# Residual tiles of the last unit: whole tiles loaded ahead, each row tile finished behind its own column block

### Which function is being tuned?

```python
def hybrid_layer(x, ...):                       # two layers, x: (4, 2048, 2048) float32
    h = rms_norm(x, pre_w)
    proj = h @ w_in
    za, zb, zc, zd, gate = jnp.split(proj, SPLITS, axis=-1)
    ya = rwkv7_mixer(...)                       # recurrent, the other three are local
    yb = swa_sink_attention(zb, sinks)
    yc = pool_mixer(zc, pool_w, pool_scale)
    yd = spatial_gating(zd, sgu_norm_w, sgu_w, sgu_b)
    y = jnp.concatenate([ya, yb, yc, yd], axis=-1) * jax.nn.silu(gate)
    return x + rms_norm(y @ w_out, post_w)      # the change lies in this line
```

### What was edited?

For the last unit alone, each residual row tile is loaded whole (128 x 2048 float32, 1 MB) into a buffer of its own, all four issued as the last projection begins: two lie in the hidden-state buffer of the unit before, one in `xt`, one in `xr`. The two "fo" steps of a row tile come behind that tile's product of the last column block, instead of behind all four, and they load nothing. The other units keep their order.

```diff
         for i in range(4):
             for h in range(2):
-                put(pos[u, "O3", 3] + 1 + 3 * (2 * i + h), "fo", u, i, h)
+                put(pos[u, "O3", i] + 1 + h if u == NU - 1 else pos[u, "O3", 3] + 1 + 3 * (2 * i + h), "fo", u, i, h)
...
+    def last_tile(i):
+
+        if i < 2:
+            return hT[(NU - 2) % 2][:].rearrange("p k t -> p (k t)").bitcast(F32)[:, i * 2048:(i + 1) * 2048]
+        return xt[:, :] if i == 2 else xr[:].rearrange("p h t -> p (h t)")
+
+    def res_half(u, i, h):
+        return last_tile(i)[:, h * 1024:(h + 1) * 1024] if u == FULLS[-1] else xr[:, h, :]
...
-        q.wait_ge(d_xr[h], ("x", u, i, h))
-        e.scalar_tensor_tensor(out=xr[:, h, :], in0=obuf(n)[:, i, h * 1024:(h + 1) * 1024], scalar=sm[:, 59:60], in1=xr[:, h, :], op0=ALU.mult, op1=ALU.add)\
+        if u == FULLS[-1]:
+            q.wait_ge(d_x0[i], ("x", u, i))
+        else:
+            q.wait_ge(d_xr[h], ("x", u, i, h))
+        xh = res_half(u, i, h)
+        e.scalar_tensor_tensor(out=xh, in0=obuf(n)[:, i, h * 1024:(h + 1) * 1024], scalar=sm[:, 59:60], in1=xh, op0=ALU.mult, op1=ALU.add)\
             .then_inc(*v_out.hit(("fo", u, i, h)))
...
-            if (m, c, h) == (2, 0, 0):
+            if (m, c, h) == (2, 0, 0) and n < NU:
                 res_load(q, u, 0)
                 res_load(q, u, 1)
+            if (m, c, h) == (0, 0, 0) and n == NU:
+                for i in range(4):
+                    last_load(q, u, i)
...
+    def last_load(q, u, i):
+        l, b, full = UNITS[u]
+        if i < 2:
+            q.wait_ge(v_out, ("fo", PEND[u], 3, 1))
+        elif i == 2:
+            q.wait_ge(a_nrm, (u, 3, "xn", 1))
+        q.e.dma_start(out=last_tile(i), in_=(x1_d if l else x_d)[b * TB + i * 128:b * TB + (i + 1) * 128, :]).then_inc(*d_x0[i].hit(("x", u, i)))
...
-        e.dma_start(out=(out_d if l else x1_d)[r0 + i * 128:r0 + (i + 1) * 128, h * 1024:(h + 1) * 1024], in_=xr[:, h, :])\
+        e.dma_start(out=(out_d if l else x1_d)[r0 + i * 128:r0 + (i + 1) * 128, h * 1024:(h + 1) * 1024], in_=res_half(u, i, h))\
             .then_inc(*d_o[h].hit(("o", u, i, h)))
         m = 2 * i + h + 1
-        if 2 <= m < 8:
+        if 2 <= m < 8 and u != FULLS[-1]:
             res_load(q, u, m)
```

### What does the profiler show before the change?

One profiled execution on the slowest core, in us unless ns is written; L12 is line 12 of the kernel. 1 busy time (PEld: TensorE's weight loads), 2 busy tenths in 40 slices (PEclk: granted clock), 3 DMA queues, 4 the chain that ended last, 5 costly groups with the idle time before them and its releaser, 6 DMA issues.

```text
span 2505.0 us, 56054 instructions; the slowest of 8 cores (2449.4 to 2505.0 us)
## 1 busy us (share of the span) xinstructions
PE 1962.5 (78%) x22208; PEld 977.1 (39%) x22208; DVE 1170.5 (47%) x1934; ACT 978.9 (39%) x1643; POOL 424.3 (17%) x686
## 2 busy tenths in 40 slices
PE   3779877587887886776899588848996998899892
PEld 1335433243443343333444244524542454354341
DVE  2345535344363444353544456455445564654432
ACT  3454335122363422366422444364234445432420
POOL 1211123000222100211200221121011212300210
PEclk9899988888998998898899889869998999899996
DMA  8787779978557667645587742232345322245243
GB/s 198 169 185 174 103 143 181 146 183 180 177 158 151 160 161 186 194 131 180 148 179 194 194 156 86 98 132 102 119 144 168 144 83 105 110 149 195 106 167 118
DMA packets 45328, 379.33 MB, mean 151 GB/s; under 512 B 5136, under 2 KB 5392, under 8 KB 22160
## 3 DMA queue, kind: packets, MB, share of 16 engines
q1 hardware_dynamic: 39024, 298.42, 34.8%
q0 software_dynamic: 6048, 77.34, 21.3%
HBM read 413.75 MB, written 91.23 MB: 202 GB/s over the span
## 4 chain that ended last, share of the span: by engine, by line
PE 51%; DMA 17%; ACT 11%; issue 9%; DVE 9%; POOL 2%; another core or an unknown queue 0%; SPq 0%; DVEq 0%; ACTq 0%; POOLq 0%
PE dense L558 23%; PE dense L553 12%; PE solve L579 7%; DMA sb_xr<-x 4%; PE comm L579 3%; DMA sb_xt<-x 2%; DMA sb_wbuf<-wsc_in 2%; PE dense L555 2%; DMA sb_wbuf<-w_in_p 2%; DMA sb_xr<-x_scratch 2%; DMA sb_wbuf<-wsc_out 1%; DVE sb_xr L1195 1%; POOL sb_tab L1341 1%; DMA sb_rk<-x 1%; DVE sb_tp L1022 1%
## 5 line engine op out<-in xcount | busy, mean ns | idle before, releaser
L558 PE MATMUL dense<-sb_hT,sb_wbuf 128*128 128x512 bf16 (+1 forms) x4464 | 1084.4, 392 | 161.3 <-DVE sb_yT L1000 48.5
L558 PEld LDWEIGHTS dense<-sb_hT,sb_wbuf 128*128 128x128 bf16 x4464 | 416.5, 101 | 665.1 <-issue 275.7
L553 PE MATMUL dense<-sb_wbuf,sb_yT 128*128 128x512 bf16 x1536 | 376.2, 394 | 41.0 <-DVE sb_rk L996 9.5
L553 PEld LDWEIGHTS dense<-sb_wbuf,sb_yT 128*128 128x128 bf16 x1536 | 142.2, 100 | 209.5 <-issue 65.8
L1057 DVE TENSOR_TENSOR sb_TT<-solve,sb_TT 128x512 bf16<-128x512 f32 x160 | 109.9, 687 | 171.4 <-PE solve L579 171.2
L1046 DVE TENSOR_TENSOR sb_PR<-solve,sb_cb 128x512 bf16<-128x512 f32 x256 | 162.9, 680 | 36.2 <-PE solve L579 35.8
L846 ACT ACTIVATE sb_aob<-dense 128x512 bf16<-128x512 f32 x96 | 57.3, 597 | 280.4 <-DVE sb_hT L1006 280.4
L1306 POOL TENSOR_TENSOR sb_Hf<-sb_hs,sb_sC 128x256 f32<-128x256 f32 x64 | 43.6, 682 | 576.3 <-DVE sb_hs L1071 576.3
L1006 DVE TENSOR_TENSOR sb_hT<-dense,sb_pw 128x512 bf16<-128x512 f32 x96 | 66.3, 690 | 159.9 <-PE dense L553 148.9
L889 ACT CAST sb_PR<-solve 128x512 bf16<-128x512 f32 x128 | 74.9, 585 | 167.0 <-PE solve L579 166.8
L996 DVE SCALAR_TENSOR_TENSOR sb_rk<-dense,sb_pcol,sb_shb 128x512 f32<-128x512 f32 x56 | 42.0, 750 | 204.8 <-ACT sb_shb L815 202.7
(11 more groups left out here) (177 smaller groups left out, 2976.3 us busy)
## 6 DMA issues: line engine op xcount, KB each, us to landing
sb_wbuf<-wsc_in SPq DMA_DIRECT2D x41, 2048.0 KB, 9.6
sb_wbuf<-wsc_in SPq DMA_DIRECT2D x35, 1536.0 KB, 8.1
sb_wbuf<-wsc_out SPq DMA_DIRECT2D x24, 2048.0 KB, 9.3
wsc_in<-w_in_p POOLq DMA_DIRECT2D x13, 2048.0 KB, 25.5
sb_wbuf<-w_in_p POOLq DMA_DIRECT2D x8, 2048.0 KB, 18.9
wsc_out<-w_out_p POOLq DMA_DIRECT2D x8, 2048.0 KB, 23.3
sb_xr<-x SPq DMA_DIRECT2D x32, 512.0 KB, 7.3
x_scratch<-sb_xr SPq DMA_DIRECT2D x32, 512.0 KB, 3.7
```

The costliest lines, as they stand in the source:

```text
L553: mm = e.matmul(P[:, :], lhsT=yT[:, k, c * 128:(c + 1) * 128], rhs=wt[:, k, :], start=s_, stop=t_)
L558: mm = e.matmul(P[:, 0:m], lhsT=wt[:, k, c * 128:(c + 1) * 128], rhs=hh[:, k, 512 - m:512], start=s_, stop=t_)
```

### How fast was the old version?

| what | value |
|---|---|
| time, median of 3 runs | 2505.78 us (2503.53 to 2520.62) |
| span of the profiled execution, slowest core | 2505.0 us |
| spans of the cores | 2449.4 to 2505.0 us |
| TensorE busy | 1962.5 us (78%) |
| VectorE busy | 1170.5 us (47%) |
| ScalarE busy | 978.9 us (39%) |
| chain that ended last | TensorE 51%, DMA 17%, ScalarE 11% |
| of it, transfers into `xr` from the first layer's result | 2% |
| from 2380 us to 2505 us, VectorE's L1195 waiting for these transfers | 29.0 us, 6 times |

### What was expected?

Residual store-load waits bound the epilogue; without them VectorE: from 2449.07, four tiles 18.0 us plus about 0.8 us reach 2467.9, the store 2470.8, 34.2 us before 2505.0. From 2505.8 that gives 2471.6; predicted 2471.5 us, range 2463 to 2482.

### Faster or slower?

New time over old: 0.986, so faster.

The changed kernel takes 2473.12 us (median of 4 runs, 2460.99 to 2480.48) against 2510.26 us for the kernel before in the same comparison: ratio 0.986, 95% interval 0.9824 to 0.9895. The profiled execution has a span of 2478.9 us; its slowest core is core 6, where the kernel before had core 5.

A forecast was written before the change was run, and what follows sets the result against it.

The forecast's parts named there:

- What bounds the end: After the last matmul: half tiles wait for residual transfers behind stores, eight multiply-adds about 6 us apart, 45.7 us of epilogue.
- What held each load: In the epilogue: each residual load may only start once the store before it has emptied the same buffer half.
- What comes in its place: Last block's closing steps: VectorE becomes the pace, 4.5 us per row tile against 3.45 us of TensorE per block.
- The terms inside that sum: VectorE per row tile: eviction 0.69 us, then 1.32 us of sums and power, then 2.48 us for two multiply-adds.
- 1.32 + 0.8: Before the first multiply-add: 1.32 us for sums and GpSimd's power, about 0.8 us more for ScalarE's first square.
- The last store and its issue: Behind the last multiply-add: one store takes 2.68 us, with its issue moving the end from 2467.9 to 2470.8.
- The price: 4 MB more queued behind the second block's weights: 14 us at 305 GB/s, ending near 2420, at most a short stall.
- The feared case: Loads at half rate: third block waits some 14 us, TensorE's last two blocks at half clock, about 2514 us; chance 0.02.

### Why was the prediction right, and which terms were off?

The main cause of the gain is that the last unit's residual loads are no longer issued one by one between its multiply-adds. In the kernel before, six of the eight half row tiles were loaded only after the multiply-add and the store of an earlier half, and VectorE stood 29.0 us waiting for those loads in the last 45 us, with TensorE done. With the four loads issued ahead and the order of the closing steps left as it was, the closing stretch (first post-norm load of the last projection to the last instruction, median of eight cores) fell from 107.6 to 80.2 us. Starting the closing steps behind each tile's own block, without the loads, gave 99.9 us; both together 72.6 us. Putting back two of the six hand-overs (store issued, then the next half loaded, between two multiply-adds), with order and bytes unchanged, cost 9.2 us, close to two sixths of the 27.4 us that the loads alone gave.

Point by point:

- What bounds the end. The prediction held that behind the last matmul only the chain of store, load and multiply-add sets the time, about 6 us a half. The chain of the changed kernel holds no transfer between the last matmuls and the last multiply-add, and 35.0 us of the closing stretch are gone; 34.2 us were forecast. For the whole, 2471.5 us were forecast and 2473.12 measured; as the runs of the changed kernel lie up to 19.5 us apart, a match this close is in part luck.
- What held each load. Here the prediction had the mechanism wrong: it let each load wait for the store that empties its place. In the kernel before this held for the first of the six loads alone (store issued at 2462.80, load at 2465.54). The other five were issued 0.42 us behind the store of the half before, which lies in the other place, because the kernel puts each load behind that half's multiply-add; stores landed within 2.8 us, so the places of these five had been free for 3.6 to 4.4 us. The forecast did not suffer, as it took away all six waits, whatever their reason. But it follows that the same two half buffers, with each load issued as soon as its place is free, would have kept part of the gain. Where a load did wait for its store, 7.9 us passed from the multiply-add of one half to that of the next half in the same place (8.5 us in the kernel with the closing steps moved alone); otherwise it was 12.6 us, two halves of 6.3 us. If all went at the former pace, the last multiply-add would start some 12 to 14 us earlier than at 2500.73 us; that is an estimate from these rows, and no run tried it.
- What comes in its place. VectorE was to be the pace, at 4.5 us a tile, as eviction, sums, power and two multiply-adds take longer than the 3.45 us in which TensorE makes a product. It is the pace; the last multiply-add ends 18.7 us behind the first eviction of the last block, 18.8 us were forecast.
- The terms inside that sum missed in opposite ways. The forecast put eviction, sums and both multiply-adds one behind the other, 4.5 us. In the order that the change makes, the next tile's eviction slips in between the two multiply-adds of a tile, so that ScalarE's square runs under the second one, and the evictions stand 4.2 to 4.4 us apart. Against that, the first tile waited longer for its scale: 2.35 us from the end of its eviction to its first multiply-add (2457.82 to 2460.17), against 1.32 + 0.8 forecast. The last store and its issue took 3.1 us instead of 2.9.
- The price. The four loads were expected to move at 305 GB/s and to end near the issue of the third block's weights, with at most a short stall. The queue ran at 403 to 423 GB/s over ten microseconds, but behind the second block's weights, and the last load landed 1.2 us after that issue. There was no stall: from the issue of the first post-norm load to the end of the second block 34.33 us went by, against 34.27 before. The feared case, a wait of 14 us and a slower TensorE behind it, did not come.

The residual was first needed at 2460.17 us and all of it had landed at 2427.2, so the loads had 33 us to spare. The Trainium skill, in "DMA: Bandwidth & Descriptors", section "Rules for kernel authors", advises to issue a transfer early, compute, and wait for it late; the trace agrees, with no wait of a multiply-add for a load where there were six. In "Perfetto Trace Analysis", section "Optimization Strategy", the Trainium skill reads a gap that repeats as a possible lack of buffers for the next tile. The trace agrees in part: four buffers in the place of two half ones took all six gaps away, and giving the last row tile only used ones brought two back, but five of the six loads in the kernel before were issued 3.6 to 4.4 us after a buffer was free.

### What carries over to other kernels?

When nothing follows a stage, a small buffer that is stored and loaded in turn shows its full cost: each hand-over of 512 KB cost 4.6 us here (27.4 us for six) while the DMA engines were half idle (busy share 0.46 from 2480 to 2505 us). Ask first what each load is issued behind: five of the six stood behind a multiply-add that they did not need. Then look for buffers that are dead by then and load the whole remainder before the last matmuls begin; starting the closing steps early gave 7.7 us on its own here. Where cores end at different times from run to run, compare a stretch with a common first instruction on every core: whole times could not have ranked these kernels, since the intervals of the loads alone (ratio 0.9824) and of the full change (0.986) overlap, and the lower ratio belongs to the kernel whose closing stretch is 7.6 us longer.

### What did the runs show of the hardware that was not expected?

- With several loads waiting in the queue one core moved 403 and 423 GB/s in two windows of 5 us; with one store and one load of 512 KB issued at a time and pauses between them, as in the end of the kernel before, it moved 155 GB/s between 2480 and 2505 us. The Trainium skill, "DMA: Bandwidth & Descriptors", section "Where 436 GB/s comes from", puts the limit between the chip's memory and a core's buffers at about 358 GB/s for each core of a pair; the windows here are above it, and whether the other core of the pair was moving data at that time is not shown.
- The cores reach the last projection at quite different times: its first post-norm load was issued between 2342.8 and 2398.3 us before, and between 2350.8 and 2406.3 us after. Core 6 was the second fastest in the one profile (2458.7 us) and the slowest in the other (2478.9 us).
